# First key step by halves, key-weight remainders on VectorE, output tiles side by side

## The diff under test

Within a key step the two halves of 512 tokens become the outer loop, each with its own wait on `h_lo`. The remainders of the first two key weights go from GpSimd to VectorE; the second stands behind the modulation sum of slice 1, which itself goes behind the first slice's two remainders. ScalarE's rounding of the second key weight goes behind the first half's rounding. The squares of the core's own rows stay behind the second half, their roots and scalings go one half further. The own rows are loaded two chunks earlier. The tables are loaded in two parts. The result is laid out partition by partition, so that several tiles of one partition are one contiguous piece in memory, and the host transposes it.

```diff
 (tables: dfin is moved ahead of mask, so that all up to it is the first part)
@@ sync
-                if c == CHUNK_OF["ada", 2]:
+                if c == CHUNK_OF["ada", 1]:
                     sp.dma_start(x_own[:, 0, :], a["x_own"][0:P, :]).then_inc(x_in[8], 16)
                     sp.dma_start(x_own[0:OWN_REST, 1, :], a["x_own"][P:WIDE, :]).then_inc(x_in[9], 16)
-                if c == CHUNK_OF["ada", KT - 1]:
-                    sp.dma_start(tab[:, :], a["tab"]).then_inc(tab_in, 16)
+                if c == CHUNK_OF["ada", KT - 1] + 2:
+                    sp.dma_start(tab[:, 0:TAB["mask"]], a["tab"][:, 0:TAB["mask"]]).then_inc(tab_in, 16)
+                if c == CHUNK_OF["query", 1] + 1:
+                    sp.dma_start(tab[:, TAB["mask"]:NTAB], a["tab"][:, TAB["mask"]:NTAB]).then_inc(late_tab_in, 16)
...
-                sp.dma_start(out_y[tiles].rearrange("k p n -> p k n"), y[:, tiles, :]).then_inc(y_out, 16)
+                sp.dma_start(out_y[:, tiles, :], y[:, tiles, :]).then_inc(y_out, 16)
@@ tensor, key_step
-                pe.wait_ge(h_lo_ok, 2 * k + 2)
-                for n, (w, h) in enumerate(((W_hi, h_hi), (W_hi, h_lo), (W_lo, h_hi))):
-                    for half in range(2):
+                for half in range(2):
+                    pe.wait_ge(h_lo_ok, 2 * k + half + 1)
+                    for n, (w, h) in enumerate(((W_hi, h_hi), (W_hi, h_lo), (W_lo, h_hi))):
                         last = mm(ps[:, b + half, :], w[slot][:, k, :], h[:, k, half * HALF_TOK:(half + 1) * HALF_TOK], k == n == 0, k == KT - 1 and n == 2)
@@ scalar (token_group becomes token_squares and token_roots)
             for n in range(3):
-                token_group(n)
+                token_squares(n)
+                token_roots(n)
             split_hi(SPLITS[0])
-            split_hi(SPLITS[1])
...
+                if n == 0:
+                    split_hi(SPLITS[1])
                 if n == 1:
-                    token_group(3)
+                    token_squares(3)
+                if n == 2:
+                    token_roots(3)
@@ gpsimd
-            split_lo(SPLITS[0])
-            split_lo(SPLITS[1])
@@ vector (token_group becomes token_means and token_norms)
             ada_sum(0)
+            def split_lo(s):
+                dve.wait_ge(w_hi_ok, s + 1)
+                dve.tensor_tensor(W_lo[s][:, :, :], W[CHUNK_OF["key", s] % NRAW][:, :, :], Fv(W_hi[s][:, :, :]), ALU.subtract).then_inc(w_lo_ok, 1)
+            split_lo(0)
...
                 if n == 1:
-                    token_group(3)
+                    ada_sum(1)
+                    split_lo(1)
+                    token_means(3)
+                if n == 2:
+                    token_norms(3)
...
                 if h == 0:
                     dve.wait_ge(h_lo_ok, 2 * KT)
+                    dve.wait_ge(late_tab_in, 16)
...
-                     ("ada", -4): lambda n: ada_sum(n) if 0 < n < KT else None, ...
+                     ("ada", -4): lambda n: ada_sum(n) if 1 < n < KT else None, ...
@@ kernel
-    out_y = nc.dram_tensor("out_y", [KT, P, OUTW], F32, kind="ExternalOutput").ap()
+    out_y = nc.dram_tensor("out_y", [P, KT, OUTW], F32, kind="ExternalOutput").ap()
```

More of the change, by code:

```diff
@@ L53 @@
 _n = 0
-for _name, _w in (("row_cos", 16), ("row_sin", 16), ("col_cos", GRID_W), ("col_sin", GRID_W), ("own_rope", 4 * MID), ("mask", WIDE),
-                  ("age_f", MID), ("age_b", MID), ("dfin", 2), ("dist", NS * MID), ("count", NS * MID)):
+for _name, _w in (("row_cos", 16), ("row_sin", 16), ("col_cos", GRID_W), ("col_sin", GRID_W), ("own_rope", 4 * MID), ("dfin", 2), ("mask", WIDE),
+                  ("age_f", MID), ("age_b", MID), ("dist", NS * MID), ("count", NS * MID)):
     TAB[_name] = _n
@@ L348, in build @@
         x_in = [sem(f"x_in{t}") for t in range(10)]
-        c_in_ok, vec_in, tab_in, xO_in, y_out = sem("c_in_ok"), sem("vec_in"), sem("tab_in"), sem("xO_in"), sem("y_out")
+        c_in_ok, vec_in, tab_in, late_tab_in, xO_in, y_out = sem("c_in_ok"), sem("vec_in"), sem("tab_in"), sem("late_tab_in"), sem("xO_in"), sem("y_out")
         dve_own, pool_own, c_ps_ok = sem("dve_own"), sem("pool_own"), sem("c_ps_ok")
@@ L682, in _, with token_squares @@
             act.activation(lgt[:, 1, :], lgt[:, 0, :], ACT.Exp, scale=-1.0).then_inc(lg_exp, 1)
-            def token_group(n):
-                group = TOKEN_GROUPS[n]
-                for t in group:
+            def token_squares(n):
+                for t in TOKEN_GROUPS[n]:
                     rows = P if t != 9 else OWN_REST
@@ L692, in token_group, with token_roots @@
                     act.activation(square, src, ACT.Square, accum_out=ssq[0:rows, t:t + 1]).then_inc(ssq_ok, 1)
+            def token_roots(n):
+                group = TOKEN_GROUPS[n]
                 act.wait_ge(mean_ok, n + 1)
@@ L1056, in ada_sum, with token_pieces, token_means, token_norms @@
                                                  accum_out=ada_cols[:, tile:tile + 1]).then_inc(ada_ok, 1)
-            def token_group(n):
+            def token_pieces(n):
                 group = TOKEN_GROUPS[n]
-                dve.wait_ge(ssq_ok, group[-1] + 1)
-                pieces = [(slice(0, P), slice(8, 9)), (slice(0, OWN_REST), slice(9, 10))] if n == 3 else [(slice(0, P), slice(group[0], group[-1] + 1))]
-                for rows, cols in pieces:
+                return [(slice(0, P), slice(8, 9)), (slice(0, OWN_REST), slice(9, 10))] if n == 3 else [(slice(0, P), slice(group[0], group[-1] + 1))]
+            def token_means(n):
+                dve.wait_ge(ssq_ok, TOKEN_GROUPS[n][-1] + 1)
+                for rows, cols in token_pieces(n):
                     ins = dve.tensor_scalar(rst[rows, cols], ssq[rows, cols], 1.0 / D, EPS, ALU.mult, ALU.add)
                 ins.then_inc(mean_ok, 1)
+            def token_norms(n):
+                group = TOKEN_GROUPS[n]
                 dve.wait_ge(root_ok, n + 1)
-                for rows, cols in pieces:
+                for rows, cols in token_pieces(n):
                     then(dve.reciprocal(rst[rows, cols], ssq[rows, cols]))
@@ L1072, in _ @@
             for n in range(3):
-                token_group(n)
+                token_means(n)
+                token_norms(n)
             dve.wait_ge(cs_ok, 1)
             ada_sum(0)
+            def split_lo(s):
+                dve.wait_ge(w_hi_ok, s + 1)
+                dve.tensor_tensor(W_lo[s][:, :, :], W[CHUNK_OF["key", s] % NRAW][:, :, :], Fv(W_hi[s][:, :, :]), ALU.subtract).then_inc(w_lo_ok, 1)
+            split_lo(0)
             def turn(n):
@@ L1384, in _ @@
             parts = {("key", -1): lambda i: ada_sum(KT + 2 * i - 6) if i >= 3 else None,
-                     ("ada", -4): lambda n: ada_sum(n) if 0 < n < KT else None, ("turn", 0): turn, ("ada", 3): gains, ("key", 0): key, ("query", 0): query, ("query", 2): decay_scale,
+                     ("ada", -4): lambda n: ada_sum(n) if 1 < n < KT else None, ("turn", 0): turn, ("ada", 3): gains, ("key", 0): key, ("query", 0): query, ("query", 2): decay_scale,
                      ("score", 0): score, ("glu", 0): glu, ("glu", 1): glu_after, ("swish", 0): lambda _: taps(7), ("mix_tok", 0): mix_before,
@@ L1459 @@
     r = run_bass_kernel_spmd(nc, maps, core_ids=list(range(CORES))).results
-    rows = [np.asarray(x["out_y"]).reshape(D, OUTW).T for x in r]
+    rows = [np.asarray(x["out_y"]).transpose(2, 1, 0).reshape(OUTW, D) for x in r]
     latent = np.concatenate([rows[c][:OWN] for c in range(CORES - 1)])[:LAT]
```

## The computation

```python
mod = silu(cond) @ ada_w + ada_b
sh1, sc1, g1, sh2, sc2, g2 = split(mod, 6)
h = rms_norm(x, n1_pre) * (1 + sc1) + sh1     # 1024 tokens x 1024
q, k, v, g_ret, u_a, u_b, gate_ret, gate_conv = split(h @ w_in, cuts)
q, k = axial_rope(q), axial_rope(k)
o = retention forward + retention backward
...
x = x + g1 * rms_norm(mixed @ w_mix_out, n1_post)
...
x = x + g2 * rms_norm((silu(a) * gl) @ ffn_w_down, n2_post)
```

## Where the time went without the edit

| | |
|---|---|
| median of three runs | 568.56 us (567.94 to 568.85) |
| time of the profiled execution | 568.57 us |
| its span on the slowest core | 566.8 us |
| TensorE busy | 521.7 us, 92% of the span |
| VectorE, ScalarE, GpSimd busy | 348.0, 182.8, 59.0 us |
| shares of the chain that ended last | PE 78%, DVE 12%, DMA 3%, ACT 3% |
| last VectorE instruction ends | 560.92 us |

### Its profile

How to read it: one execution, slowest core, us unless ns; L and a number is a source line. 1 busy time by engine, 2 the same in 40 slices (tenths; PEclk the granted TensorE clock), 3 DMA queues, 4 the chain that set the end, 5 groups by cost and what they waited for, 6 DMA issues and landing times.

```text
span 566.8 us, 9059 instructions; the slowest of 8 cores (562.6 to 566.8 us)
## 1 busy us (share of the span) xinstructions
PE 521.7 (92%) x3562; PEld 491.5 (87%) x3562; DVE 348.0 (61%) x773; ACT 182.8 (32%) x367; POOL 59.0 (10%) x62
## 2 busy tenths in 40 slices
PE   2269999999999999999999989999989999999991
PEld 0258887987889999999999989999969999999991
DVE  2698689685998499998898563124563444441003
ACT  6768712021102342322221264502343323332100
POOL 0210206115161200000000000000130000000000
PEclk9999999999999999999999999999989999999996
DMA  8999664677477467744778767988858888888822
GB/s 250 335 338 329 222 213 150 202 210 219 159 222 254 149 221 218 229 141 120 260 227 258 241 202 226 273 261 245 249 199 236 260 261 251 266 254 262 265 73 43
DMA packets 37949, 127.38 MB, mean 225 GB/s; under 512 B 3934, under 2 KB 8030, under 8 KB 37779
## 3 DMA queue, kind: packets, MB, share of 16 engines
q1 hardware_dynamic: 34691, 124.09, 70.7%
q10 hardware_dynamic: 3216, 2.71, 1.5%
HBM read 124.09 MB, written 2.70 MB: 224 GB/s over the span
## 4 chain that ended last, share of the span: by engine, by line
PE 78%; DVE 12%; DMA 3%; ACT 3%; SPq 1%; issue 1%; POOL 0%; ACTq 0%; DVEq 0%; POOLq 0%
PE ps L435 76%; DMA W<-chunks 3%; DVE K L1132 1%; DVE K L1112 1%; DVE t L1110 1%; DVE t L1111 1%; PE ps L473 1%; SPq L417 1%; DVE M L1145 1%; DVE W L1055 1%; SPq L425 0%; ACT conv_y L873 0%; ACT L820 0%; ACT M L771 0%; DVE gn_v L1257 0%
## 5 line engine op out<-in xcount | busy, mean ns | idle before, releaser
L435 PEld LDWEIGHTS ps<-m,W 128*128 128x128 f32 x832 | 108.3, 191 | 5.0 <-issue 3.1
L435 PE MATMUL ps<-m,W 128*128 128x150 f32 x832 | 109.7, 293 | 2.6 <-POOL m L1010 1.8
L435 PE MATMUL ps<-hO,W 128*128 128x150 f32 (+1 forms) x768 | 107.0, 299 | 0.5 <-ACT sig_r L820 0.5
L435 PEld LDWEIGHTS ps<-hO,W 128*128 128x128 f32 x768 | 106.0, 188 | 1.0 <-ACT sig_r L820 0.7
L1199 DVE SCALAR_TENSOR_TENSOR conv_y<-u,vec,conv_y 128x150 f32<-128x150 f32 x240 | 70.1, 369 | 0.0
L1055 DVE SCALAR_TENSOR_TENSOR W<-W,c_row 128x1024 f32<-128x1024 f32 x48 | 60.8, 1313 | 2.3 <-DMA W<-chunks 2.2
L435 PE MATMUL ps<-h_hi,W_hi 128*128 128x512 f32 x128 | 42.3, 412 | 7.5 <-DVE h_lo L1083 7.5
L1373 DVE SCALAR_TENSOR_TENSOR cv<-ps,vec,cv 128x148 f32<-128x148 f32 x44 | 16.4, 372 | 50.3 <-ACT cv L919 50.3
L435 PE MATMUL ps<-g,W 128*128 128x148 f32 x352 | 44.5, 289 | 0.0
L435 PEld LDWEIGHTS ps<-g,W 128*128 128x128 f32 x352 | 44.4, 190 | 0.0
L435 PE MATMUL ps<-h_lo,W_hi 128*128 128x512 f32 x128 | 40.4, 398 | 0.0
(11 more groups left out here) (194 smaller groups left out, 688.0 us busy)
## 6 DMA issues: line engine op xcount, KB each, us to landing
W<-chunks SPq DMA_DIRECT2D x222, 512.0 KB, 5.2
x_all<-x_seq SPq DMA_DIRECT2D x8, 512.0 KB, 10.1
out_state<-st_sb ACTq DMA_DIRECT2D x8, 256.0 KB, 3.9
tab<-tab SPq DMA_DIRECT2D x1, 1821.0 KB, 15.2
xO<-x_mid ACTq DMA_DIRECT2D x1, 600.0 KB, 10.9
x_own<-x_own SPq DMA_DIRECT2D x1, 512.0 KB, 19.3
out_y<-y SPq DMA_DIRECT2D x1, 296.0 KB, 4.8
out_y<-y SPq DMA_DIRECT2D x2, 148.0 KB, 5.4
```

The costliest lines, as they stand in the source:

```text
L435: mm = lambda out, l, r_, start, stop: pe.matmul(out, l, r_, start=start, stop=stop)
```

## Forecast, written ahead of the run

From 33.3 us on TensorE hardly waits, so the key projection's start was taken to set everything behind it. Early start 0.1 plus last stores 0.5 made 0.6 us, about 567.9 us, range 566.5 to 569.2.

## On the chip

New time over old: 0.9937, so faster.

The changed kernel takes 564.91 us (564.56 to 565.12), the kernel before beside it 568.51 us (567.92 to 569.12): ratio 0.9937, 95% interval 0.9924 to 0.9949, or 3.6 us faster. Most of it lies behind the last VectorE instruction.

What follows compares the result with a forecast made beforehand.

Steps and rivals of the forecast that it cites:

- The term that was mis-sized: At the kernel's end, the last stores need 5.4 us to land; pieces of twice the length or more save 0.5 us.
- The early start of the key projection: First half starts about 28.4 us, five earlier; nearly all given back, about 0.1 us stays, 0.6 either way.
- The second key weight's remainder: VectorE's second subtraction, behind two products and the own rows, was put at 34.3 us, its matmuls at 37.0.
- step two: In the key projection, TensorE idles inside this step and ends it near 42.4 us instead of 42.46.
- The subtraction beside GpSimd: A modulation-sum product took 2.92 us instead of 1.21 during GpSimd's subtraction; the change takes both out of the way.
- The way to the other side: VectorE falls behind a further step, half-speed matmul spacing lasts into step two: costs 1.4 us, gives 569.5; slower 0.12.
- The tables: The moved table loads were claimed to bring no wait.

## Review

### Why the prediction was wrong

**The cause of the gain.** The kernel is 3.6 us faster mainly because its last stores, behind which nothing else runs, write long pieces of memory instead of short ones. The result's layout changed alone gave 0.53% (ratio 0.9947, 0.9927 to 0.9968) of the 0.63% of the whole change; everything but the layout gave 0.16% (0.9984, 0.9974 to 0.9994). On the slowest core of each profile the last VectorE instruction ends at nearly the same time, 560.92 us before and 560.87 us after, and the wait for the stores falls from 5.0 to 1.4 us.

**The term that was mis-sized.** The prediction took the landing of the last two stores, 5.4 us, and put 0.5 us on pieces of twice the length or more. The landing became 3.6 us shorter, and the layout alone gave 3.0 us of the kernel's time. The estimate of 0.5 us rested on no row, while two readings in the trace of the kernel before spoke for more. First, the DMA engines were full while the rate fell from 302 to between 118 and 134 GB/s, so the stores were no small load on top of a fixed delay. Second, the same stores with the same pieces landed in 2.5 and 2.9 us on two cores of the same execution, against 4.4 to 5.5 on the other six. Only the slowest core was read, and its 5.4 us were taken for the price of any store.

**Number of pieces or something else?** With the new places kept but eight bytes left free behind each tile, so that 1,024 pieces of 592 bytes are written again, the kernel took as long as before (ratio 1.0006, 0.9994 to 1.0017). With the old order and each piece begun at a multiple of 256 bytes it still took 0.9972 of the time before (0.9959 to 0.9986). So the length and number of the pieces carry most of the gain; the two go together here, since the bytes are the same, and no run tells them apart. Where short pieces lie or begin counts too: these two runs write equal pieces and differ by 0.34%. Only beginnings were placed; short pieces that also end at such multiples were not tried.

**The early start of the key projection.** The prediction said that the first matmuls would go five microseconds earlier and that VectorE, which took over the subtractions, would give nearly all of it back within two steps. That is what the trace shows. The start came at 28.97 us (forecast 28.4) instead of 33.30. The second key weight's remainder let TensorE go on at 34.44 us (forecast 34.3). TensorE stood again inside step two until VectorE had the remainder of `h`, and ended that step at 42.23 us (forecast 42.4) instead of 42.46. Averaged over the eight cores, the first key's rotation starts at 65.41 us instead of 65.94, and at 65.63 us with all but the new layout instead of 66.16 with the layout alone: 0.5 us both times, where 0.1 with 0.6 either way was forecast. These means are of one execution each, and one late core raises the mean of the kernel before; by the medians of the cores it is 0.3 and 0.7 us. The time agrees: everything but the layout gave 0.9 us, with 0.3 to 1.5 in the interval. So four microseconds of lead are worth about half of one, because the chain of work that ends last only changed from TensorE to VectorE. This term too was forecast low, but mostly within its width.

**The subtraction beside GpSimd.** The prediction noted a product of the modulation sum that was slow on VectorE while GpSimd subtracted. It took 2.92 us there, 2.60 to 3.37 us over the eight cores, and takes 1.22 to 1.23 us on all of them with GpSimd idle. On the slowest core that pays for more than one of the two subtractions of 1.22 us that VectorE now makes. No run moved the subtraction alone, so the cause of the slow product is read from the traces and not shown by an experiment.

**The way to the other side did not come.** The prediction's strongest case for a slower kernel, 569.5 us, had VectorE fall a further step behind and the half-speed spacing of the first matmuls last into step two. From 39.89 us on the matmuls follow each other at 0.23 us; the half-speed spacing of 0.43 us ended before step two, as in the kernel before. The tables, now loaded in two parts, brought no wait, as forecast.

**Range and chances.** The prediction gave the start of the kernel a width of 0.6 us and the end none, although the end had a landing time of 5.4 us as its only row. Its range, 566.5 to 569.2 us, reaches 1.4 us below the forecast of 567.9; the end alone gave 2.5 us more than its 0.5.

### What to carry to other kernels

What runs behind the last compute instruction overlaps with no work: read its DMA rows on every core, not only on the slowest, and compare packets, engine share and GB/s there before putting a price on it. Lay an output out so that what one partition stores at once is one contiguous piece, and let the host transpose. A lead at the start of a pipeline is worth only what the next engine in the chain does not take back: follow it two or three steps on.

### What the runs showed of the hardware

**Stores of short pieces landed later where the neighbouring core stored at nearly the same time.** For each pair of cores: how far apart their last VectorE instructions end (each core's time counts from its own first instruction), and what the last two stores took on each.

| pieces of 592 bytes | cores 0, 1 | cores 2, 3 | cores 4, 5 | cores 6, 7 |
|---|---|---|---|---|
| kernel before: apart | 0.11 us | 0.11 us | 3.47 us | 0.29 us |
| landing | 5.5, 5.4 us | 5.3, 5.1 us | 2.9, 2.5 us | 5.2, 4.4 us |
| all but the layout: apart | 0.48 us | 1.84 us | 1.33 us | 0.16 us |
| landing | 5.0, 5.8 us | 3.5, 4.3 us | 4.3, 3.2 us | 5.7, 5.4 us |

The DMA view of core 5 of the kernel before, whose partner ends 3.47 us later:

```profile
issues: line engine op xcount, KB each, median us to landing
out_y<-y SPq DMA_DIRECT2D x1, 296.0 KB, 2.9
out_y<-y SPq DMA_DIRECT2D x2, 148.0 KB, 2.5
```

In these two executions the pairs that end within 0.5 us of each other land in 4.4 to 5.8 us, those at least 1.3 us apart in 2.5 to 4.3. Stretches of half a microsecond of the same core 5, with the columns as above:

```profile
559.00:559.50 0.50, 0.00 (x0) 0.00 (x0) 0.47 (x2) 0.00 (x0) 0.00 (x0) 0.50 1.00 308
559.50:560.00 0.50, 0.00 (x0) 0.00 (x0) 0.17 (x1) 0.00 (x0) 0.00 (x0) 0.50 1.04 306
560.00:560.50 0.50, 0.00 (x0) 0.00 (x0) 0.00 (x0) 0.00 (x0) 0.00 (x0) 0.50 0.79 233
560.50:561.00 0.50, 0.00 (x0) 0.00 (x0) 0.00 (x0) 0.00 (x0) 0.00 (x0) 0.50 0.78 232
```

Here full engines still move 306 GB/s, where those of core 1, with its neighbour 0.11 us apart, fell to between 118 and 134. The gap at which the stores ease is not the same for all layouts: with the pieces 600 bytes apart, pairs 0.6 to 1.2 us apart still took 5.4 to 6.5 us. With the long pieces no such thing is seen: cores 2 and 3 of the changed kernel end 0.23 us apart and land in 1.9 us each. The Trainium skill, "HBM Reference", section "Specifications (TRN2)", says that the two cores of a memory domain share its bandwidth. The pairs here fit such a sharing, if they are the cores of neighbouring numbers, but a fixed bandwidth to share does not explain the fall, since the long pieces of close pairs did not slow. No run moved one core's store against its partner's, so this is read from the traces and not shown by an experiment.

**A store is not over when its last packet is.** On the slowest core of the kernel before no packet runs from 564.0 us on, and SyncE's wait ends some 2.3 us later. On its core 5, whose neighbour stored 3.47 us apart, this tail is about 1.0 us, and on the slowest core after the change about 0.3 us. The Trainium skill, "DMA: Bandwidth & Descriptors", section "Anatomy of one DMA — SWDGE (gpsimd) path", puts most of a transfer's fixed time, about 2 us, on the confirmation that the last byte has landed; it speaks of transfers that GpSimd issues, and the stores here are issued by SyncE. The trace agrees that there is such a tail, but not that it is fixed: with the long pieces the whole store lands in 1.8 us, packets included.
